# Prompt attention of a hybrid layer: heads of both groups in one unit, values as the stationary operand

**Profile.** One profiled execution on the slowest core, in us unless ns is written; L12 is line 12 of the kernel. 1 busy time (PEld: TensorE's weight loads), 2 busy tenths in 40 slices (PEclk: granted clock), 3 DMA queues, 4 the chain that ended last, 5 costly groups with the idle time before them and its releaser, 6 DMA issues. The chain is left out here.

```text
span 3668.4 us, 48382 instructions
## 1 busy us (share of the span) xinstructions
PE 3050.1 (83%) x17167; PEld 2645.7 (72%) x17167; DVE 1508.2 (41%) x3336; ACT 1134.4 (31%) x2011; POOL 620.3 (17%) x983
## 2 busy tenths in 40 slices
PE   4799979998497649599999356899986799999996
PEld 3677758786395449577777123888875799999995
DVE  3456546564414640144555311111133444444446
ACT  3577757774421211143344000111112211111112
POOL 6556546650001000000000374000000000000000
PEclk9899989998798859777788655699998899999998
DMA  9778768871413233300000332411122211111111
GB/s 120 103 114 117 113 100 122 119 109 59 161 42 116 95 103 127 100 18 12 6 12 0 111 105 63 139 46 40 29 87 99 69 46 57 34 51 51 34 34 46
DMA packets 268889, 276.13 MB, mean 75 GB/s; under 512 B 51738, under 2 KB 224270, under 8 KB 268088
## 3 DMA queue, kind: packets, MB, share of 16 engines
q1 hardware_dynamic: 209470, 180.94, 18.2%
q0 software_dynamic: 43520, 67.82, 11.5%
q10 hardware_dynamic: 15738, 25.40, 3.9%
HBM read 241.17 MB, written 36.71 MB: 76 GB/s over the span
## 5 line engine op out<-in xcount | busy, mean ns | idle before, releaser
L232 POOL DMA_DIRECT2D raw<-in_cache_nsa_kv x768 | 457.0, 595 | 348.1 <-issue 307.1
L2193 PE MATMUL bank<-u2H,fwiH 128*128 128x344 f32 x1056 | 338.3, 320 | 39.2 <-DVE fwiL L2560 39.2
L405 ACT ACTIVATE cy<-bank 64x512 f32<-64x512 f32 x512 | 303.0, 592 | 116.9 <-PE bank L286 109.9
L2193 PE MATMUL bank<-u2H,fwiL 128*128 128x344 f32 x1056 | 337.9, 320 | 0.0
L2193 PE MATMUL bank<-u2L,fwiH 128*128 128x344 f32 x1056 | 337.7, 320 | 0.0
L2193 PE MATMUL bank<-cxH,cwH 128*128 128x512 f32 x768 | 324.5, 423 | 3.3 <-DVE cxL L517 3.3
L2193 PE MATMUL bank<-cxH,cwL 128*128 128x512 f32 x768 | 307.0, 400 | 0.0
L2193 PE MATMUL bank<-cxL,cwH 128*128 128x512 f32 x768 | 306.8, 399 | 0.0
L2193 PEld LDWEIGHTS bank<-u2H,fwiH 128*128 128x128 f32 x1056 | 199.5, 189 | 39.7 <-issue 39.7
L2193 PEld LDWEIGHTS bank<-u2H,fwiL 128*128 128x128 f32 x1056 | 199.2, 189 | 0.0
L2193 PEld LDWEIGHTS bank<-u2L,fwiH 128*128 128x128 f32 x1056 | 198.7, 188 | 0.0
(11 more groups left out here) (479 smaller groups left out, 6411.3 us busy)
## 6 DMA issues: line engine op xcount, KB each, us to landing
raw<-in_cache_nsa_kv POOLq DMA_DIRECT2D x768, 64.0 KB, 8.2
fwi<-in_w_ffn_in SPq DMA_DIRECT2D x44, 512.0 KB
raw<-in_cache_nsa_kv SPq DMA_DIRECT2D x256, 64.0 KB
wada<-in_w_ada ACTq DMA_DIRECT2D x8, 2048.0 KB
fwo<-in_w_ffn_out SPq DMA_DIRECT2D x22, 512.0 KB
gwg<-in_w_in SPq DMA_DIRECT2D x20, 512.0 KB
mwada<-in_w_ada SPq DMA_DIRECT2D x4, 2048.0 KB, 9.0
mwada<-in_w_ada_final SPq DMA_DIRECT2D x4, 2048.0 KB, 8.0
```

Of the source, the lines that this page charges most:

```text
L232: eng.dma_start(raw[8 * q:8 * q + 8, t % 2, nt], pages[bass.ds(at[n], 1), :, :, P * kv:P * kv + P] .rearrange("o n s c -> (o n) s c")).the ...
L405: ins = act.activation(y[HD * odd:HD * odd + HD, kk % 3, 0:2, g, 0:HP], k.bank[6 + odd][HD * g:HD * g + HD, :].rearrange("p (i r) -> p r i ...
L2193: mm = pe.matmul(out, a[x], b[y], start=start and n == 0, stop=stop and n == 2)
```

**Starting point.**

| what | value |
|---|---|
| median of three runs | 3674.04 us |
| the profiled execution: its time / its span | 3669.99 us / 3668.4 us |
| mean granted TensorE clock of the span | 0.873 |
| PE busy in the span | 3050.1 us (83%) |
| DVE / ACT / POOL busy in the span | 1508.2 / 1134.4 / 620.3 us |
| first and last work of the prompt attention stage | 1559.7 and 2022.6 us |

**Task.**

```python
def masked_softmax(s, mask):
    s = jnp.where(mask, s.astype(jnp.float32), NEG)
    m = jnp.max(s, axis=-1, keepdims=True)
    e = jnp.where(mask, jnp.exp(s - m), 0.0)
    return e / jnp.maximum(jnp.sum(e, axis=-1, keepdims=True), 1e-30)
...
    s_c = jnp.einsum('btghd,bngd->btghn', qg, kc) + bias_c
    p_c = masked_softmax(s_c, (dist_c >= 0)[:, None, None, :])
    o_c = jnp.einsum('btghn,bngd->btghd', p_c.astype(vc.dtype), vc)
...
    s_s = jnp.einsum('btghd,btgkd->btghk', qg, k_sel) + bias_s
    p_s = masked_softmax(s_s, (dist_s >= 0)[:, :, :, None, :])
    o_s = jnp.einsum('btghk,btgkd->btghd', p_s.astype(v_sel.dtype), v_sel)
    dist_w = qpos[:, None] - wpos[None, :]
    mask_w = ((dist_w >= 0) & (dist_w < WINDOW) & (wpos >= 0)[None, :])[:, None, None, :]
    bias_w = jnp.transpose(table[rel_bucket(dist_w)], (0, 2, 3, 1))
    s_w = jnp.einsum('btghd,bsgd->btghs', qg, kw) + bias_w
    p_w = masked_softmax(s_w, mask_w)
    o_w = jnp.einsum('btghs,bsgd->btghd', p_w.astype(vw.dtype), vw)
    shp = (b, tq, NSA_HEADS, HEAD_DIM)
    return gates[..., 0:1] * o_c.reshape(shp) + gates[..., 1:2] * o_s.reshape(shp) + gates[..., 2:3] * o_w.reshape(shp)
```

**Change tried.** A unit is now one tile of 128 queries and a pair of heads of each group, four heads in all, and there are 16 units instead of 64, in the order ti = 1, 3, 5, 7, 6, 4, 2, 0, unrolled. Scores come in slots: the two groups' products, of rows 0 to 63 and 64 to 127 of the array, go one after the other into a pair of banks, and there are two pairs. A step is at most one slot of the next unit's scores, four transposes of one tile of this unit (one for each head) into one bank, and the products of the tile before. In these the values are stationary, 64 columns of the array for each group, and 256 columns of turned probabilities move. All branches add up in one bank, so the probabilities are multiplied by gate over sum before they are turned, by GpSimd, in place. The result comes out in the layout of the merge. `exp_at` and `rr_at` (not shown) put the exponentials one or two steps after the branch's last scores and the factors two or three steps after them. The copy of a turned tile is ScalarE's in a step with scores and VectorE's in the others. All eight bias strips are loaded ahead, during the stage before.

```diff
+            for i in range(4):
+                for g in range(G):
+                    strip = bass.AP(k.biasfwd_d.tensor, (4 * g + i) * NFWD, [[1, P], [1, T]])
+                    sp.dma_start(k.strip[:, 4 * g + i, :], strip).then_inc(k.s_strip[i], 16)
...
+    units = [(ti, ip) for ti in (1, 3, 5, 7, 6, 4, 2, 0) for ip in range(2)]
+    NU = len(units)
+    SELB, CMPB, WINB = range(3)
+    GATE = (1, 0, 2)
+    COL = (0, T, T + 64)
+    SW = T + 64 + 5 * P
+    RING = 6
...
+    def tiles_of(ti):
+
         nw = min(ti + 1, 5)
-        win = [(WOFF + P * s, P) for s in range(5 - nw, 5)]
-        return sel, win, [(COFF, min(8 * ti + 7, NCP))]
-
-
-
-    fills = []
-    for u, (g, ti) in enumerate(units):
-        n = sum(len(x) for x in ptiles(ti))
-        a = m = 0
-        while a < n:
-            w = min(4, n - a) - (n - a == 5)
-            fills.append((u, a, w, m))
-            a, m = a + w, m + 1
-    NFA = sum(1 for f in fills if f[3] % 2 == 0)
-    NFD = len(fills) - NFA
-
-    def copied(upto, odd):
-
-        return sum(1 for f in fills[:upto] if f[3] % 2 == odd)
+        return ([(SELB, P * m, P, m) for m in range(ti + 1)] + [(CMPB, COL[CMPB], min(8 * ti + 7, NCP), 0)]
+                + [(WINB, COL[WINB] + P * (5 - nw + m), P, ti + 1 - nw + m) for m in range(nw)])
+
+    def slots_of(ti):
+
+        n = P * (ti + 1)
+        return ([(SELB, ii, a, min(512, n - a)) for ii in range(2) for a in range(0, n, 512)] + [(None, 0, 0, 0)]
+                + [(WINB, ii, P * max(ti - 3, 0), n - P * max(ti - 3, 0)) for ii in range(2)])
...
+    groups, first = [], []
+    for u in range(-1, NU):
+        sl = list(range(slot0[u + 1], slot0[u + 2])) if u + 1 < NU else []
+        tl = list(range(tile0[u], tile0[u + 1])) if u >= 0 else []
+        first.append(len(groups))
+        for m in range(max(len(sl), len(tl))):
+            last = m + 1 >= len(tl) and u >= 0
+            groups.append((sl[m:] if last else sl[m:m + 1], tl[m:m + 1]))
+            if last:
+                break
+    first.append(len(groups))
+    NGR = len(groups)
+    by_act = [bool(groups[m][0]) for m in range(NGR) for _ in groups[m][1]]
...
+            for u, (ti, ip) in enumerate(units):
+                for br in range(3):
+                    pool.wait_ge(s_rr, 3 * u + br + 1)
+                    c, w = start_col(ti, br), width(ti, br)
+                    for r in range(4):
+                        ins = pool.tensor_scalar(S[:, u % 2, r, c:c + w], S[:, u % 2, r, c:c + w], rr[:, u % 2, br, r:r + 1], None, ALU.mult)
+                    ins.then_inc(s_scl, 1)
...
-            def scores(i, u):
-                g, ti = units[u]
-                half = slice(HD * g, HD * g + HD)
-                q = qh[half, P * ti:P * ti + P]
-                if ti == 0:
-                    pe.wait_ge(s_q, i * G + (g + 1))
-                pe.wait_ge(s_add, i * NU + (u + 1))
-                n = P * (ti + 1)
-                for a in range(0, n, 512):
-                    pe.matmul(k.bank[a // 512][:, 0:min(512, n - a)], q, k.ksT[half, a:min(a + 512, n)], start=True, stop=True)
...
+            def scores(q):
+                u, br, ii, a, w = slots[q]
+                ti, ip = units[u]
+                t = slice(P * ti, P * ti + P)
+                if q >= 2:
+                    pe.wait_ge(s_add, q - 1)
+                if br is None:
+                    nn = min(8 * ti + 7, NCP)
+                    for ii in range(2):
+                        for g in range(G):
+                            half = slice(HD * g, HD * g + HD)
+                            if ti >= 4:
+                                pe.matmul(k.bank[2 * (q % 2) + g][:, P * ii:P * ii + P], k.qT[half, 2 * ip + ii, t],
+                                          k.kwT[half, P * (ti - 4):P * (ti - 3)], start=True, stop=True)
+                            mm = pe.matmul(k.bank[2 * (q % 2) + g][:, 256 + 64 * ii:256 + 64 * ii + nn], k.qT[half, 2 * ip + ii, t],
+                                           k.kcpT[half, 0:nn], start=True, stop=True)
+                else:
+                    key = k.ksT if br == SELB else k.kwT
+                    for g in range(G):
+                        half = slice(HD * g, HD * g + HD)
+                        mm = pe.matmul(k.bank[2 * (q % 2) + g][:, 0:w], k.qT[half, 2 * ip + ii, t], key[half, a:a + w], start=True, stop=True)
+                mm.then_inc(s_sc, 1)
+
+            def turn(n):
+                u, br, col, kk, _ = tiles[n]
+                pe.wait_ge(s_scl, 3 * u + br + 1)
+                if n >= 3:
+                    na, nd = evicted(n - 2)
+                    if by_act[n - 3]:
+                        pe.wait_ge(s_eva, na)
+                    else:
+                        pe.wait_ge(s_evd, nd)
+                for r in range(4):
+                    mm = pe.transpose(k.bank[4 + n % 3][0:kk, P * r:P * r + P], S[:, u % 2, r, col:col + kk], k.ident[:, :])
+                mm.then_inc(s_T, 1)
+
+            def values(n):
+                u, br, _, kk, tt = tiles[n]
+                na, nd = evicted(n + 1)
+                if by_act[n]:
+                    pe.wait_ge(s_eva, na)
+                else:
+                    pe.wait_ge(s_evd, nd)
+                if n == tile0[u] and u:
+                    pe.wait_ge(s_o, u)
+                for g in range(G):
+                    if br == CMPB:
+                        v = k.vcp[0:kk, HD * g:HD * g + HD]
+                    else:
+                        at = (384 if br == SELB else 640) + HD * g
+                        v = k.kv[:, tt, at:at + HD]
+                    mm = pe.matmul(k.bank[7][HD * g:HD * g + HD, 0:256], v, PT[0:kk, n % RING, 256 * g:256 * g + 256],
+                                   start=(n == tile0[u]), stop=(n == tile0[u + 1] - 1))
                 mm.then_inc(s_pv, 1)
...
-                        mm = pe.matmul(k.bank[7][:, HD * GATE[br]:HD * GATE[br] + HD], PT[0:tl[m][1], u % 2, t, :], v,
-                                       start=(m == 0), stop=(m == len(tl) - 1))
...
+            for m, (sl, tl) in enumerate(groups):
+                for q in sl:
+                    scores(q)
+                for n in tl:
+                    turn(n)
+                for n in groups[m - 1][1] if m else []:
+                    values(n)
+            for n in groups[-1][1]:
+                values(n)
...
+        def evict(eng, n, sem, act):
+            u, br, _, kk, _ = tiles[n]
+            eng.wait_ge(s_T, n + 1)
+            if n >= RING:
+                eng.wait_ge(s_pv, n - RING + 1)
+            if act:
+                eng.activation(PT[0:kk, n % RING, :], k.bank[4 + n % 3][0:kk, :], ACT.Copy).then_inc(sem, 1)
+            else:
+                eng.tensor_copy(PT[0:kk, n % RING, :], k.bank[4 + n % 3][0:kk, :]).then_inc(sem, 1)
...
+            def addmax(q, br, r, part, col, w, bc, bias, last):
+                u, g = slots[q][0], r // 2
+                ins = dve.tensor_tensor_reduce(S[:, u % 2, r, col:col + w], k.bank[2 * (q % 2) + g][:, bc:bc + w], bias, 1.0, NEG,
+                                               ALU.add, ALU.max, mxp[:, u % 2, br, r, part:part + 1])
+                if last:
+                    ins.then_inc(s_add, 1)
...
+            def factors(u, br):
+
+                ti, ip = units[u]
+                gate = k.small[:, ti, 0:24].rearrange("p (g i r) -> p g i r", g=G, r=3)[:, :, 2 * ip:2 * ip + 2, GATE[br]]
+                dve.wait_ge(s_exp, 3 * u + br + 1)
+                ch.link(dve.tensor_scalar(rr[:, u % 2, br, :], ls[:, u % 2, br, :], 1e-30, None, ALU.max))
+                ch.link(dve.reciprocal(rr[:, u % 2, br, :], rr[:, u % 2, br, :]))
+                row = rr[:, u % 2, br, :].rearrange("p (g i) -> p g i", g=G)
+                dve.tensor_tensor(row, row, gate, ALU.mult).then_inc(s_rr, 1)
...
+            for m, (sl, tl) in enumerate(groups):
+                for q in sl:
+                    sums(q)
+                for u, br in rr_at[m]:
+                    if ready[u, br] < m:
+                        factors(u, br)
+                for q in sl:
+                    u, br = slots[q][0], slots[q][1]
+                    br = CMPB if br is None else br
+                    if ready[u, br] == m and not any(x > q and slots[x][1] == br for x in sl):
+                        bounds(u, br, q)
+                for u, br in rr_at[m]:
+                    if ready[u, br] == m:
+                        factors(u, br)
+                for n in tl:
+                    if not by_act[n]:
+                        evict(dve, n, s_evd, False)
...
-                ch.link(dve.tensor_tensor(ob[:, :, :], k.bank[7][:, 0:3 * HD].rearrange("p (b d) -> p b d", b=3),
-                                          rr[:, :].unsqueeze(2).to_broadcast([P, 3, HD]), ALU.mult))
-                dve.tensor_reduce(oA[:, ti, bass.ds(i, 1), g, :].rearrange("p o d -> p (o d)"), ob[:, :, :].rearrange("p b d -> p d b"),
```

(192 more changed lines are left out.)

82 lines of the change are left out of this document (6 added, 76 removed).

**Predicted.** TensorE was taken to pace prompt attention: 250 to 330 us at the old clock, other engines closer, some 50 us for lockstep and thin units. Stage about 325 instead of 460, minus 135: 3538 us, 8 in 10 between 3485 and 3610.

**Effect.** The kernel now needs 2.9% less time.

The kernel with the change takes 3568.12 us (median of 4 runs, 3563.78 to 3575.52), the kernel before 3672.18 us in the same session (3669.33 to 3681.82): a ratio of 0.9714, 95% interval 0.9689 to 0.9739. That is 104 us less, inside the forecast range.

What follows compares the result with a forecast made beforehand.

Steps and rivals of the forecast that it cites:

- The main cause: Prompt attention: TensorE sets the pace, busy 426 of 457 us; the two groups' products overlap, by rows only inferred.
- TensorE's terms: Prompt attention: value products 63 us, scores about 60 if overlapped, transposes about 75; TensorE 200 to 260 us in all.
- steps in lockstep and thin units: Prompt attention: steps in lockstep and the thin first and last units cost some 50 us more.
- Values stationary: Value products: 1056 passes of 64 columns, 148 us, become two 256-column passes per group for 148 tiles, some 63 us.
- the swap save by itself: Value products with wider moving columns: 126 us if the two groups do not run side by side, against 148 before.
- The clock: Prompt attention: TensorE's 200 to 260 us become 250 to 330 at the clock of before, mean granted 0.79.
- GpSimd, the term that was mis-sized: Multiply of some 70,000 columns at its copy's 1.03 us per 1024: about 75 us over 16 units, hidden.
- The prediction's way to slower: GpSimd's multiply several times slower than its copy paces the stage at over 460 us, ending at 3700; slower 0.04.
- The rest of the kernel stays: Outside prompt attention: the change acts on that one stage, and everything else stays as before.
- VectorE and ScalarE: Prompt attention: VectorE near 210 us after losing output work and gaining copies; ScalarE near 190 with exponentials and copies.

**Why the prediction was right, and where its steps were not.**

The forecast was 3538 us in a range of 3485 to 3610, with a stage of 325 us instead of 460. The kernel took 3568.12 us, where the kernel before took 3672.18, and the stage, prompt attention, 335.5 us instead of 462.9. Direction, range and the main reason held; several terms of the sum did not, and that they came out near the forecast is in part luck.

**The main cause: the two groups now share TensorE's array.** The prediction said that TensorE paces the stage and that adjacent products of the two groups overlap, by columns (seen before in products on four strips, 0.12 us a pass) and by rows (only inferred). Both overlaps are there. With all products of the two groups put on the same rows and the same columns, the stage took 426.9 us instead of 335.5, and the kernel 3650.36 us: 91 of the 127 us by which the change shortens the stage. The other 36 are no saving of work. Stage length times mean granted clock, an estimate of the stage at the full clock, is 366 us before (462.9 x 0.79) and 406 with nothing side by side (426.9 x 0.95): at equal clocks the new order without the overlap is longer than the old one, and it was shorter only by its higher clock. At the high clock a pair of 512-wide scores takes 1.13 us overlapped and 1.98 not, and a tile's pair of value products 0.65 and 1.08. By the Trainium skill, TensorEngine Tiling (Array Packing), section Theoretical Speedup, a small dimension of at most 64 allows up to twice the speed. The trace agrees, with 1.75 times for the scores and 1.66 for the products, by the lengths of the groups.

**TensorE's terms, a quarter too small.** The prediction took 0.43 us for 512 moving columns, overlapped in pairs, and 75 us for all transposes. In a step with wide scores that is 0.86 us of scores, 0.51 of transposes and 0.43 of products, 1.80 in all. At the high clock the three groups start 1.06, 0.59 and 0.58 us apart, 2.23 in all. Its stage of 325 us leaves TensorE about 275 us of work beside the 50 for steps in lockstep and thin units. It was busy 282 us and idle 53: the work was larger and the clock higher than reckoned. Of the idle time 26 us lay behind GpSimd, which the prediction called hidden, and 22 behind the copies of turned tiles.

**Values stationary.** The prediction said that 64-column passes with a 128x128 load each were TensorE's largest item, and that 256 moving columns would cut it. With the probabilities made stationary again, and nothing else changed, the products took 163 us instead of 94 and the stage 399.2 instead of 335.5. But that run loses the strips too, and it is they that pay. In the kernel before, at the high clock, 24 passes took 2.79 us:

```profile
2004.36 2.79 PE L1733 MATMUL bank<-kv,PTp 128*128 128x64 f32 x24
```

That is 0.93 us for the eight passes of one tile and four heads. With the values stationary but the products of both groups in one strip, a tile took 1.00 us from start to start; side by side it takes 0.58. So fewer and wider passes saved nothing at the same clock; the swap is worth its while because the strips exist only with the values stationary. The step of the prediction that had the swap save by itself (126 us without overlap) failed: 148 tiles at 1.00 us are 148, and at the 0.93 of before they would be 138. The 148 us that it was set against were read at a mean clock of 0.79.

**The clock, a term that the prediction kept as it was.** It reckoned TensorE's 200 to 260 us at the mean granted clock of before, 0.79; the stage got 0.90. As an estimate, length times mean clock goes from 366 us to 302 (335.5 x 0.90): 64 us at the full clock, 71 us at 0.90. The other 56 of the 127 us go with the clock. In the kernel before, each of the four rounds began with a stretch at the low level, as the first of these windows, and went on at the high one, as the second; the stage after has one beginning, the third (the granted clock stands third from the end):

```profile
1680.00:1720.00 40.00, 35.27 (x107) 25.37 (x107) 14.34 (x68) 11.82 (x38) 0.00 (x0) 0.50 0.00 0
1740.00:1760.00 20.00, 19.89 (x140) 16.54 (x139) 13.51 (x64) 9.60 (x33) 0.29 (x1) 1.00 0.00 0
...
1585.00:1605.00 20.00, 15.14 (x72) 8.47 (x72) 9.00 (x58) 9.79 (x33) 10.48 (x20) 0.57 0.00 1
```

The mean clock doesn't follow from TensorE's busy share alone. With the scores alone on one half of the rows TensorE was busy 93% of the stage at a clock of 0.72 and the stage took 468.8 us. With the values serial as well it was busy 93% again, at 0.95, in 426.9 us. All ten executions of the first kernel lay between 3670.82 and 3698.12 us and all four of the second between 3646.42 and 3662.07, so it belongs to the program and not to chance. What in the program does it stays open. One guess was tested and fell for the new kernel: with the units of few keys put in the middle of the stage too, the clock stayed at 0.89 and the stage at 338.8 us. Whether they bring on the low stretches of the kernel before wasn't tested.

**GpSimd, the term that was mis-sized.** The prediction took its multiply at the rate of its copy, 1.03 us for 1024 columns, some 75 us in all, and called it hidden. It took 2.84 us, and 606 ns for 128 columns, so 2.50 ns a column with 0.29 us beside them; GpSimd was busy 228 of the 335.5 us. With the multiply cut to one column of each row the stage took 298.3 us and the kernel 3526.81 us, so it cost 37 us. VectorE's small operations were slower beside it: the first one of a factor (gate over sum) took 279 ns on average with the multiply and 171 without. How much of the 37 us came by that way isn't shown. The prediction's way to slower, a multiply several times slower than the copy that sets the pace at over 460 us, was thus half true: its rate was nearly three times worse, but not enough to pace the stage. The Trainium skill, GPSIMD Engine Reference, section 4.1 Engine selection, puts operations of one input at "roughly line-rate"; the measurement differs. This multiply, of one tensor and one factor for each partition, took 1.56 us for 512 columns, where VectorE's sum of two inputs of 512 columns took 0.69. It takes 2.9 times as long a column as GpSimd's own copy of one column to 7403 in the kernel before, on 64 partitions (6.35 us, 0.86 ns a column):

```profile
L1024 POOL COPY rev<-tab 64x7403 f32<-64x7403 f32 x1 | 6.3, 6348 | 0.0
```

The measured rate decides.

**The rest of the kernel stays.** In instructions it did, but for eight loads of bias strips that go out earlier. In time it took 3205.5 us in the profile before and 3229.1 after, which ate 24 us of the stage's 127. The difference arises in the first stage, where pages of the cache are loaded: the last of GpSimd's loads was issued at 806.3 us before and 823.4 after, and the last transpose of these pages started at 860.8 and 884.1.

```profile
L232 POOL DMA_DIRECT2D raw<-in_cache_nsa_kv x768: 594/594/835, 4.1 to 806.3; - x192
...
L232 POOL DMA_DIRECT2D raw<-in_cache_nsa_kv x768: 594/594/841, 4.1 to 823.4; - x192
```

Not every execution with the change pays it. The run without the multiply has every other part of the change, its last load went out at 802.1 us, and its other stages took 3206.2 us in the profiled execution; in the other five experiments they took 3217.2 to 3229.3. That is one profile of each kernel, so whether the change makes the late end more likely stays open.

**VectorE and ScalarE** were put at 210 and 190 us and came to 184 and 171; neither set the pace, and both errors were harmless. In the stage the clock, better than reckoned, nearly cancelled TensorE's longer steps and GpSimd's slower multiply, 335.5 us against 325: that is luck. Of the 30 us between forecast and result, most is the later start of the stage.

**What to carry to other kernels.**

Where products have a depth or a width of 64, put two independent ones next to each other on different row halves (in different banks) or column strips before touching anything else: here it gave 91 us. Choose which operand is stationary by whether it makes such strips possible. Before moving work to an idle GpSimd, price it by the same operation and not by its copy. And read the granted clock beside the length of every experiment on TensorE, since an edit to its work can move it (here from 0.90 to 0.72); the lengths of two variants are only comparable with both numbers.

**What the runs showed of the hardware that was not expected.**

- Row halves, transposes of the whole array and column strips followed one another without a visible pause: a step took 2.23 us, less than the 2.44 us that the three groups' lengths add up to (1.13, 0.66 and 0.65; their ends, which are modelled, overlap). A small cost of changing between them isn't excluded.
- A kernel with more overlap can be slower than one with less: scores serial and values overlapped 468.8 us at a granted clock of 0.72, both serial 426.9 us at 0.95. In the first, stretches of 40 us with TensorE busy for 40.00 us stood at 0.50.
- Work taken off GpSimd came with a higher clock of TensorE. Without the multiply the mean clock went from 0.90 to 0.97; of the 37 us gained, some 14 are work and waits by length times clock (302 against 289 us, at 0.90) and the rest goes with the clock. Whether TensorE's shorter waits (25.8 and 6.3 us) are the cause isn't shown.
- GpSimd's multiply of float32 columns by a factor for each partition runs at 2.50 ns a column, its copy at 0.86. It doesn't slow VectorE's sums from PSUM (689 ns with it and without), but it does slow some of VectorE's operations of four columns in SBUF: 279 and 171 ns on average, at most 889 and 200, while a reciprocal beside them stays at 178.
